# Attention order, shifted seams and root chains of a three-layer block reordered, with a split first panel

**Profiler page.** The page is one execution under the profiler, slowest core; times in us unless marked ns, Lnnn a source line. Parts: engine busy times, 40 slices in busy tenths (PEclk is TensorE's granted clock), DMA queues, the critical chain, the costliest instruction groups (busy, mean ns, idle before and its releaser), DMA issues.

```text
span 2229.5 us, 29278 instructions
## 1 busy us (share of the span) xinstructions
PE 2155.1 (97%) x11544; PEld 1756.9 (79%) x11544; DVE 1298.9 (58%) x2312; ACT 871.0 (39%) x1532; POOL 132.5 (6%) x148
## 2 busy tenths in 40 slices
PE   7999989999999999998999999999989999999998
PEld 6866668888888888885678888888888888888887
DVE  4267763877766578635763687765465545333324
ACT  4156653544432254426652454442141234222221
POOL 0000000200000110001410200000020011000001
PEclk9999989999999999999999999999999999999999
DMA  8110001232336423230003233227413222232332
GB/s 264 57 47 21 27 12 48 86 104 95 95 123 226 143 74 106 95 95 29 1 1 114 67 107 94 93 89 240 162 53 109 95 76 76 95 95 95 88 92 67
DMA packets 60952, 203.72 MB, mean 91 GB/s; under 512 B 6928, under 2 KB 9488, under 8 KB 60560
## 3 DMA queue, kind: packets, MB, share of 16 engines
q1 hardware_dynamic: 58224, 193.46, 27.1%
q10 hardware_dynamic: 2592, 8.39, 1.2%
HBM read 197.63 MB, written 2.10 MB: 90 GB/s over the span
## 4 chain that ended last, share of the span: by engine, by line
PE 85%; DVE 8%; ACT 4%; issue 1%; POOL 1%; DMA 0%; DVEq 0%; SPq 0%; ACTq 0%
PE bank L722 24%; PE bank L726 24%; PE bank L724 24%; ACT pbuf L1428 1%; PE bank L1113 1%; PE bank L901 1%; DVE pbuf L1982 1%; PE bank L996 1%; DVE wlo L1684 1%; POOL h L626 1%; PE bank L1119 1%; PE bank L950 1%; PE bank L973 1%; ACT whi L1257 1%; DVE xlo L1706 1%
## 5 line engine op out<-in xcount | busy, mean ns | idle before, releaser
L722 PE MATMUL bank<-xhi,whi 128*128 128x512 f32 (+1 forms) x1848 | 709.4, 384 | 25.2 <-DVE xlo L1706 12.0
L726 PE MATMUL bank<-xhi,wlo 128*128 128x512 f32 (+1 forms) x1848 | 701.7, 380 | 0.0
L724 PE MATMUL bank<-xlo,whi 128*128 128x512 f32 (+1 forms) x1848 | 701.6, 380 | 0.0
L1257 ACT ACTIVATE whi<-raw 128x1024 fp32r<-128x1024 f32 (+1 forms) x322 | 334.5, 1040 | 740.4 <-PE bank L726 718.5
L1684 DVE TENSOR_TENSOR wlo<-raw,whi 128x1024 fp32r<-128x1024 f32 (+1 forms) x322 | 391.1, 1215 | 304.5 <-ACT whi L1257 304.0
L722 PEld LDWEIGHTS bank<-xhi,whi 128*128 128x128 f32 x1848 | 349.4, 189 | 100.9 <-DVE xlo L2303 12.4
L726 PEld LDWEIGHTS bank<-xhi,wlo 128*128 128x128 f32 x1848 | 349.3, 189 | 72.6
L724 PEld LDWEIGHTS bank<-xlo,whi 128*128 128x128 f32 x1848 | 349.8, 189 | 70.2
L722 PE MATMUL bank<-hid_hi,whi 128*128 128x512 f32 (+1 forms) x624 | 226.2, 362 | 0.0
L726 PE MATMUL bank<-hid_hi,wlo 128*128 128x512 f32 (+1 forms) x624 | 224.4, 360 | 0.0
L724 PE MATMUL bank<-hid_lo,whi 128*128 128x512 f32 (+1 forms) x624 | 224.2, 359 | 0.0
(11 more groups left out here) (271 smaller groups left out, 2549.2 us busy)
## 6 DMA issues: line engine op xcount, KB each, us to landing
raw<-w SPq DMA_DIRECT2D x298, 512.0 KB, 3.5
ada_w<-w_ada SPq DMA_DIRECT2D x64, 384.0 KB, 4.1
raw<-w SPq DMA_DIRECT2D x24, 384.0 KB, 3.2
h<-xT ACTq DMA_DIRECT2D x8, 256.0 KB, 9.1
w_k<-w_cmp ACTq DMA_DIRECT2D x1, 2048.0 KB, 9.6
w_v<-w_cmp ACTq DMA_DIRECT2D x1, 2048.0 KB, 7.8
out_t<-h SPq DMA_DIRECT2D x16, 128.0 KB, 1.8
dk<-stg ACTq DMA_DIRECT2D x2, 256.0 KB, 6.5
```

Of the source, the lines that this page charges most:

```text
L722: pe.matmul(bk[:, tok], whi[w][:, cols], hi[:, k, tok], start=k == 0, stop=False, skip_group_check=split)
L724: pe.matmul(bk[:, tok], whi[w][:, cols], lo[:, k, tok], start=False, stop=False, skip_group_check=split)
L726: return pe.matmul(bk[:, tok], wlo[w][:, cols], hi[:, k, tok], start=False, stop=last, skip_group_check=split)
L1257: act.activation(whi[g % SLOTS][:, 0:n], raw[g % RAWS][:, 0:n], ACT.Copy).then_inc(s_hi, 1)
```

**Timings so far.**

| what | value |
|---|---|
| time, median of 3 | 2230.74 us |
| the profiled execution's own time | 2231.27 us |
| its span | 2229.5 us |
| TensorE busy | 2155.1 us (97%) |
| VectorE busy | 1298.9 us (58%) |
| ScalarE busy | 871.0 us (39%) |
| chain that ended last | TensorE 85%, VectorE 8%, ScalarE 4% |

**Computes.**

```python
# first block, two layers: sparse attention, then a state-space mixer
hn = rms_norm(h, gains[0])
m = nsa_mixer(hn, ...) or ssd_mixer(hn, ...)
h = h + rms_norm(m, gains[1])
f = conv_ffn(rms_norm(h, gains[2]), ...)        # up 2*2816, conv of width 3, gate, down
h = h + rms_norm(f, gains[3])
# second block, one layer: modulated norms
h = modulate(rms_norm_2(x, norm_gains[0]), sh_m, sc_m)   # h*(1+scale)+shift
x = x + g_m * rms_norm_2(short_conv_mixer(h, ...), norm_gains[1])
h = modulate(rms_norm_2(x, norm_gains[2]), sh_f, sc_f)
x = x + g_f * rms_norm_2(swiglu(h, ...), norm_gains[3])
```

**Modification.**

- The first panel is loaded, rounded and split in halves, and token tiles come over two queues ahead of panels 1 and 2; TensorE then takes panels 0, 1, 2 one after another, not block by block in turn.
- In the attention VectorE masks step i+2 ahead of normalising step i+1; ScalarE takes outputs a step earlier, between the second and third exponential, and rounds a panel at the end of a step; TensorE makes value products ahead of compressed scores.
- In the shifted seams the HEAD modulation follows the reciprocal at once, and TAIL updates and squares come later.
- ScalarE takes roots straight from the sums in PSUM, with scale and epsilon in the instruction; the mean-square step on VectorE is gone, in the state-space mixer too (not shown).

```diff
-            for g in range(RAWS):
+            def load_tokens(j):
+
+                sp.dma_start(h[:, j, :], xT[:, j, :]).then_inc(s_x[j], 16)
+
+            sp.dma_start(raw[0][:, 0:D // 2], w8[0][:, 0:D // 2]).then_inc(s_first, 16)
+            load_tokens(1)
+            sp.dma_start(raw[0][:, D // 2:D], w8[0][:, D // 2:D]).then_inc(s_raw[0], 16)
+            for j in (3, 5, 7):
+                load_tokens(j)
+            for g, j in ((1, 3), (2, 5)):
+                sp.wait_ge(s_x[j], 16)
                 load(g)
+            sp.wait_ge(s_x[KD - 1], 16)
...
-            for kb in range(KD):
-                pe.wait_ge(s_xt, XT["NSA_IN"] + kb + 1)
-                for c in range(3):
-                    if kb == 0:
+            for c in range(3):
+                for kb in range(KD):
+                    if c == 0:
+                        pe.wait_ge(s_xt, XT["NSA_IN"] + kb + 1)
+                    if c == 0 and kb == 0:
+                        pe.wait_ge(s_first_lo, 1)
+                    elif kb == (KD // 2 if c == 0 else 0):
                         pe.wait_ge(s_lo, c + 1)
                     mm = product(psum_ap(c), c, kb, kb, kb == KD - 1, xhi, xlo)
-                    if kb == KD - 1:
-                        mm.then_inc(s_pe, 1)
+                mm.then_inc(s_pe, 1)
...
                 if units and i % 4 == 0:
                     turn_compressed(i // 4)
+                if i >= 1:
+                    pv(i - 1)
                 if i >= 0 and after_step(i) is not None:
                     compressed_scores(after_step(i))
-                if i >= 1:
-                    pv(i - 1)
 
...
                            in_head=[((2, 0), step(spread_after, post, TAIL, out_name))]
-                           + [((2, 2 + j), step(sums_shifted, q, TAIL, j)) for j in range(6)],
-                           third=[((3, 2), step(sums_shifted, q, TAIL, 6)), ((3, 4), step(sums_shifted, q, TAIL, 7)),
-                                  ((3, 7), spread_tail)])
+                           + [((2, 3 + j), step(sums_shifted, q, TAIL, j)) for j in range(5)],
+                           third=[((3, j - 5), step(sums_shifted, q, TAIL, j)) for j in range(5, 8)]
+                           + [((3, 5), spread_tail)])
...
             def stats_root(q, half=None):
-                act.wait_ge(s_ms, NORM[q, half])
-                act.activation(root[:, few(half)], ms[:, few(half)], ACT.Sqrt).then_inc(s_sqrt, 1)
+                act.wait_ge(s_stat, NORM[q, half])
+                act.activation(root[:, few(half)], stat_bank(q, half)[:, few(half)], ACT.Sqrt, scale=1.0 / D,
+                               bias=eps).then_inc(s_sqrt, 1)
...
+            load_tokens(0)
+            load_tokens(2)
+            act.wait_ge(s_pool, 1)
+            chain(act.activation(small[:, 29:30], small[:, 30:31], ACT.Copy))
+            load_tokens(4)
+            load_tokens(6)
+            half = D // 2
+            act.wait_ge(s_first, 16)
+            act.activation(whi[0][:, 0:half], raw[0][:, 0:half], ACT.Copy).then_inc(s_first_hi, 1)
+            act.wait_ge(s_gain, 16)
             for j in range(KD):
-                act.dma_start(h[:, j, :], xT[:, j, :]).then_inc(s_x[j], 16)
-            act.wait_ge(s_gain, 16)
-            for g in range(3):
+                act.wait_ge(s_x[j], 16)
+                act.activation(xhi[:, j, :], h[:, j, :], ACT.Copy, scale=col("gains", j)).then_inc(s_xh, 1)
+                if j == 1:
+                    act.wait_ge(s_raw[0], 16)
+                    act.activation(whi[0][:, half:D], raw[0][:, half:D], ACT.Copy).then_inc(s_hi, 1)
+            for g in range(1, 4):
...
-            def exps(s):
+            def exps(s, heads_):
                 n, b = (step_of(s)[1] + 1) * P, s % 4
                 act.wait_ge(s_nb, 1 + s)
-                for g in range(4):
+                for g in heads_:
...
             for i in range(-2, STEPS + 2):
-                if i - 1 in PANEL_ENDS:
-                    weight_hi(PANEL_ENDS[i - 1] + SLOTS)
                 if i == -2:
                     compressed_exps(0)
-                if i >= 2:
-                    out_hi(i - 2)
                 if 0 <= i < STEPS:
                     keep_turned(i)
                 if i + 2 < STEPS:
-                    exps(i + 2)
+                    exps(i + 2, (0, 1))
+                if 1 <= i <= STEPS:
+                    out_hi(i - 1)
+                if i + 2 < STEPS:
+                    exps(i + 2, (2, 3))
                 if i >= 0 and after_step(i) is not None:
                     compressed_exps(after_step(i))
+                if i - 1 in PANEL_ENDS:
+                    weight_hi(PANEL_ENDS[i - 1] + SLOTS)
...
                 take_tail(before, m, 3)
+                operand(HEAD, 0)
                 stats_root(post, TAIL)
+                operand(HEAD, 1)
                 weight_hi(last_of(before) + SLOTS)
-                for j in range(KD):
+                for j in range(2, KD):
                     operand(HEAD, j)
-                    if j:
-                        squares(TAIL, (j - 1,))
-                squares(TAIL, (KD - 1,))
+                    if j >= 4:
+                        squares(TAIL, (j - 4,))
+                squares(TAIL, range(4, KD))
                 stats_root(q, TAIL)
...
-            def mean_square(q, half=None):
-
-                cols = few(half)
-                dve.wait_ge(s_stat, NORM[q, half])
-                dve.tensor_scalar(ms[:, cols], stat_bank(q, half)[:, cols], 1.0 / D, EPS, ALU.mult, ALU.add)\
-                    .then_inc(s_ms, 1)
...
+            half = D // 2
+            dve.wait_ge(s_first_hi, 1)
+            dve.tensor_tensor(wlo[0][:, 0:half], raw[0][:, 0:half], whi[0][:, 0:half].bitcast(F32), ALU.subtract)\
+                .then_inc(s_first_lo, 1)
+            for j in range(KD):
+                operand_lo("NSA_IN", j, lambda k: col("gains", k))
+                if j == 2:
+                    dve.wait_ge(s_hi, 1)
+                    dve.tensor_tensor(wlo[0][:, half:D], raw[0][:, half:D], whi[0][:, half:D].bitcast(F32),
+                                      ALU.subtract).then_inc(s_lo, 1)
+            for g in range(1, 4):
...
-                if i >= -1 and i + 1 < STEPS:
-                    scaled(i + 1)
                 if i >= 2:
                     out_low(i - 2)
                 if i + 2 < STEPS:
                     masked(i + 2)
+                if i >= -1 and i + 1 < STEPS:
+                    scaled(i + 1)
                 if i >= 0 and after_step(i) is not None:
                     compressed_masked(after_step(i))
                 if i == -2:
                     weight_lo(Q_FIRST + 1 + SLOTS)
-                if i - 1 in PANEL_ENDS:
-                    weight_lo(PANEL_ENDS[i - 1] + SLOTS)
+                if i - 2 in PANEL_ENDS:
+                    weight_lo(PANEL_ENDS[i - 2] + SLOTS)
...
                 tail_square(before, m, 2)
+                inverse_root(q, HEAD)
+                modulate(HEAD, 0)
+                modulate(HEAD, 1)
+                low(HEAD, 0)
                 weight_lo(first + 2)
-                mean_square(q, HEAD)
-                inverse_root(q, HEAD)
-                mean_square(post, TAIL)
                 inverse_root(post, TAIL)
-                modulate(HEAD, 0)
-                for j in range(KD):
+                for j in range(1, KD):
                     if j + 1 < KD:
                         modulate(HEAD, j + 1)
                     low(HEAD, j)
-                    update(TAIL, (j,))
-                    if j == 3:
+                    if j >= 3:
+                        update(TAIL, (j - 3,))
+                    if j == 4:
                         weight_lo(first + 3)
-                mean_square(q, TAIL)
+                update(TAIL, range(5, KD))
                 inverse_root(q, TAIL)
```

More of the change, by code:

```diff
@@ L291, in build @@
         gmod = sb("gmod", [P, 4, KD])
-        ms, root, rt = small[:, 0:4], small[:, 4:8], small[:, 8:12]
+        root, rt, eps = small[:, 4:8], small[:, 8:12], small[:, 26:27]
         arena = base[0]
@@ L375, in build @@
         s_x = [sem(f"x_tile_landed{k}") for k in range(KD)]
+        s_first = sem("first_half_panel_landed")
+        s_first_hi = sem("first_half_panel_hi")
+        s_first_lo = sem("first_half_panel_lo")
         s_gain = sem("gains_landed")
@@ L394, in build @@
         s_stat = sem("token_sums_made")
-        s_ms = sem("mean_squares_made")
         s_sqrt = sem("roots_made")
@@ L594, in _ @@
             chain = Chain(pool, s_pool)
+            chain(pool.memset(small[:, 30:31], 0.0))
             chain(pool.memset(ident[:, :], 0.0))
@@ L618, in _ @@
             chain.wait()
-            pool.memset(small[:, 31:32], 0.0).then_inc(s_const, 1)
+            pool.memset(eps, EPS).then_inc(s_const, 1)
             def add_update(name, half, js=range(KD)):
@@ L674, in sums_before @@
                 if q:
-                    pe.wait_ge(s_ms, NORM[q, None] - 1)
```

(42 more changed lines are left out.)

**Effect.** Faster: a run takes 1.6% less time than it did.

The changed kernel takes 2193.9 us, the median of 4 runs (2192.85 to 2194.42), against 2230.48 us for the kernel before on the same chip: a ratio of 0.9841, 95% interval 0.9827 to 0.9855, 36.6 us less. The profiled execution took 2193.54 us, its span is 2191.8 us, 37.7 us shorter than before.

A forecast was written before the change was run, and what follows sets the result against it. TensorE, busy for 97% of the span, was taken as the bound, so only its waits and lower clock could be won: 4 + 14 + 8 + 1 = 27 us of 2230.7, less 3 us reappearing, gives 2207 us, range 2194 to 2222.

The forecast's parts named there:

- The ring in the attention: Attention: mask, exponentials and normalising form a ring because VectorE normalises one step ahead of masking the next; masking first breaks it.
- The way to slower that the forecast named: Attention: ScalarE waits for value products between exponentials; at 1.5 us for each of 32 steps, 2266 us; slower 0.05.
- the attention term: Attention: 11 us of TensorE's waits back, plus 3 us of some 8 us lost to the lower clock; 14 us.
- The three waits that the forecast named: Attention, TensorE: 11.3 us for copied transposes, 5.0 ahead of compressed scores, 4.5 for output quarters; 11 of 20.8 us back.
- 3 us aside for the whole kernel: Whole kernel: 3 us taken off the 27 us gain for waits that reappear elsewhere.
- one window, 300 to 360 us: Attention: mean clock 0.87 in this stretch, some 8 us lost; shorter waits win 3 of them.
- The shifted seams: Two shifted seams, 11.3 us of TensorE waits: later updates win 6 us of waits and 2 us of clock.
- the step named: Shifted seams: VectorE sits 3.23 us on the spread for the first tail update, the next head tile behind it.
- The start: First product waits 10.5 us; half a panel and earlier table loading let it start near 7 us; 4 us won.
- The root chains: Chains other than the seams': dropping the mean-square steps shortens them by 1 us in all.

**Why the prediction was right on the direction and short on the size.**

The forecast was 2207 us, 23.5 us less than before; measured were 36.6 us less. **The main cause of the gain is one move on VectorE in the attention: masking step i+2 ahead of normalising step i+1.** With that move alone the kernel took 2214.5 us against 2231.5, 16.9 us less.

- *The ring in the attention.* The forecast said that mask, exponentials and normalising form a ring through VectorE and ScalarE, which masking first breaks. That held: VectorE's 41.5 us of waits for exponentials fell to 0.7 us. The move also puts the output split ahead of normalising; what share that has was not tried. The forecast also counted on ScalarE's new places for panel rounding and outputs, and on value products covering the wait ahead of the compressed scores. Nothing shows a gain of waits from these: with ScalarE's order alone the kernel took 2241.7 us, 10.3 us more, and TensorE's idle time in the attention is the same with VectorE's move alone (15.8 us) as with all of it (15.7 us). The 3.7 us by which the attention is shorter than with VectorE's move alone are little more than the 1.7 and 2.3 us by which two runs of the same attention differed. The way to slower that the forecast named, exponentials held by the value products, is thus real where VectorE normalises first: ScalarE's wait for value products grew from 13.9 to 29.6 us. In the changed kernel it is 13.5 us.
- *The size of the attention term failed.* It was 11 us of waits and 3 us of clock, 14 us; measured are 19.9 us. The three waits that the forecast named fell from 20.8 to 5.0 us, more than it hoped, but waits of 8.5 us (0.4 before) came up, for normalised probabilities and for query and key panels being taken out of their bank, where it had set 3 us aside for the whole kernel; all idle time fell by 6.9 us. Busy time of the same products fell by 13.0 us, and that was mis-sized. Some 8 us of it, 13.0 less the 4.7 below, are by estimate the clock's, against 3 expected: the forecast took the loss from one window, 300 to 360 us, and gave back less than half of it, while the mean over the whole stage was 0.96 of 262.8 us, some 10 us in all, and the clock is now 1.00 throughout. The other 4.7 us are waits that the forecast did not name, as they count as busy time: scores that came one mask at a time, six times eight products in 1.49 us where they now take 0.71 at the same clock. With them the waits come to 11.6 us, close to the 11 expected, but by luck, since their parts differ.
- *The shifted seams.* Expected were 6 us of waits and 2 us of clock; measured are 11.8 us, of which 6.3 us are idle time. With the tail updates put back beside the head tiles, 7.8 of the 11.8 us were lost again, so the step named, VectorE held at the spread with the next head tile behind it, is the larger part. One thing was read in the wrong order: the forecast has TensorE run at 0.50 after VectorE sat at the spread. In the trace of the second seam the clock had fallen by 1834.5 us, in TensorE's wait of 2.35 us for the first head tile, and VectorE's wait began at 1835.4. Part of that wait is a result of the clock: with unread products in TensorE's waits of the kernel before, the clock stayed at 1.00, VectorE's 3.23 us became 1.86, and the two seams were 2.0 to 3.1 us shorter, with VectorE's and ScalarE's queues left as they were. That is what the lower clock cost by itself, at or above the 2 us expected; busy time fell by 5.6 us between the kernels.
- *The start.* 4 us expected, 4.2 us measured up to the attention (that stage differs by 2.4 us between runs of unchanged code). TensorE starts at 7.8 us instead of 10.5.
- *The root chains.* 1 us expected; the end is 0.1 us shorter, the feed-forward stages 0.05 us. The 1.6 us of the state-space stage are within what that stage varies by.

So the direction and the main mechanisms held; the attention's 14 us were sized too low, by its clock and by waits hidden in busy time, and the seams' 8 us with it. What a full clock alone would give in the attention, with the ring left in place, stays open: unread products in the late steps took 5.5 us of idle time and 5.7 us of the other products' busy time away, but were 17.1 us of work themselves, and the stage grew by 5.9 us.

The Trainium skill, "TensorE: Matmul & The Clock Gate", Part 1, tells of a gate with two levels, 1.2 and 2.4 GHz, that activity releases, not of a frequency that is scaled. The traces agree: in steps of half a microsecond the second seam of the kernel before shows 1.00, then 0.50 for some 10 us, with values between (0.66, 0.60) only where it changes; and it stayed at 1.00 when unread products took the place of the waits of 2.35 and 1.66 us.

**What to carry to other kernels.**

Where two engines hand the same buffers back and forth, look at the order in the queue of the engine that waits longest for the other: work that needs nothing new should stand ahead of work that waits, and an engine that is busy for 58% of the span can still set the pace. Price a wait of TensorE with the stretch behind it: sum the granted clock over the whole stage, since short waits can cost twice, once as idle time and once at half rate. Busy time can hide waits, too: compare what one group of the same products takes in different places. An order can cost time with the ring closed (ScalarE's alone, 10.3 us) and show no such loss in a kernel where the ring is open, so parts of such a change are to be tried together as well as one by one; whether ScalarE's order brings anything of its own there was not tried.

**What was not expected of the hardware.**

The same waits do not always cost the clock. With the tail updates put back, TensorE had waits of 0.84, 0.16 and 1.66 us one after another in both seams, and nearly the same work around them. In the first seam the granted clock fell to 0.50 at about 1611.8 us, a microsecond behind the wait of 0.84 us and two ahead of the one of 1.66, and stayed there until about 1618.6; in the second it was 1.00 throughout. The first seam's stage gave back 4.84 us, the second's 2.93. What decides it stays open.

A float32 product of 128x128 by the identity stands as two in the records (16 products as 32), and 16 of them took 3.82 us, twice what had been planned for.
